# One block for the first two projections and all first loads, the samples' softmax moved into the second projection, and neighbouring blocks of a decoder step folded

## The edit

- The loads of constants, of x and of the first two weight blocks, `qkv` and `rwkv` stand in one `nc.Block`; the large constant table is loaded last.
- The samples' softmax (`SampleSoftmax`) works on the scores where they are, without the way through DRAM: its sums follow the first block product of `rwkv`, its spread over the pages (`spread`) the second.
- In `block_product` a block that isn't a stage's first runs in three passes over its tiles, and waits for `wlo` only at the third.
- The blocks around the store of `shift`, the first value pages, the chunks' memsets, the store of the RWKV state, the loads of the memory and the samples' state, the stores of `mk` and `mv`, and the resets before `wo` and `co` go into their neighbours.

```diff
-        with nc.Block() as block:
-            @block.sync
-            def _(sp):
-                sp.dma_start(vt[:, :], vec).then_inc(const_in, 16)
-                sp.dma_start(cn[:, :], con).then_inc(const_in, 16)
-                sp.dma_start(raw[:, 0, :], w[0, :, :]).then_inc(raw_in[0], 16)
-                sp.wait_ge(const_in, 32)
-            @block.tensor
-            def _(pe):
-                pe.sem_inc(pe_done, 2)
-            @block.vector
-            def _(dve):
-                dve.sem_inc(out_done, 2)
...
             def block_product(pe, g, j, u, first=False, sums=False, batch=None):
-                pe.wait_ge(wlo_done, g + 1)
+                pe.wait_ge(whi_done, g + 1)
                 pe.wait_ge(out_done, j + 1)
-                for k in range(KT):
-                    if first:
+                pairs = ((whi, ah), (whi, al), (wlo, ah))
+                by_tile = [(wt, at, k) for k in range(KT) for wt, at in pairs]
+                by_pass = [(wt, at, k) for wt, at in pairs for k in range(KT)]
+                for step, (wt, at, k) in enumerate(by_tile if first else by_pass):
+                    if first and step % 3 == 0:
                         pe.wait_ge(lo_done, k + 1)
-                    ks = slice(k * 128, k * 128 + 128)
-                    for wt, at in ((whi, ah), (whi, al), (wlo, ah)):
-                        for i, (a, m) in enumerate(spans):
-                            mm = pe.matmul(bank[2 * u + i][:, 0:m], wt[:, u, ks], at[:, k, a:a + m],
-                                           start=(k == 0 and wt is whi and at is ah),
-                                           stop=(k == KT - 1 and wt is wlo))
-                    if batch is not None and k % 4 == 2:
-                        paged.product(pe, batch, k // 4)
-                    if sums and k == 11:
+                    if step == (0 if first else 2 * KT):
+                        pe.wait_ge(wlo_done, g + 1)
+                    for i, (a, m) in enumerate(spans):
+                        mm = pe.matmul(bank[2 * u + i][:, 0:m], wt[:, u, k * 128:k * 128 + 128], at[:, k, a:a + m],
+                                       start=(step == 0), stop=(step == 3 * KT - 1))
+                    if batch is not None and step % 12 == 8:
+                        paged.product(pe, batch, step // 12)
+                    if sums and step == 38:
                         pe.wait_ge(added, KT - 1)
                         sum_squares(pe, stat[1][:, 2, :])
...
+                    if soft:
+                        weight_hi(act, whi, g0 + 2, 0, h0 + 1)
+                        soft.exps(act)
+                        weight_hi(act, whi, g0 + 3, 1, h0 + 1)
+                    with act.Fori(2 if soft or (stat and not squared) else 1, n // 2) as t:
...
+                    if tail:
+                        tail.reset(dve)
+                    if dve_begins:
+                        dve_begins(dve)
...
+                    if soft:
+                        soft.pairs(dve)
+                    def turn(t, pages, soft=None):
                         for u in range(2):
+                            if soft and u:
+                                soft.softmax(dve)
...
+                    if soft:
+                        turn(0, False, soft)
+                        soft.weights(dve)
+                    with dve.Fori(1 if soft else 0, min(tp, n // 2 - 1)) as t:
...
+                        if soft:
+                            (soft.sums, soft.spread)[u](pe)
...
+            def pairs(self, dve):
+                q4, qs, tmp = self.q4, self.qs, self.tmp
+                dve.memset(q4[:, :, :, :], 0.0).then_inc(self.q4_ready, 1)
+                dve.tensor_tensor(tmp[:, 0:1], V("lam_q"), V("lam_k"), ALU.mult).then_inc(self.ready.sem, 1)
+                dve.wait_ge(self.ready.sem, self.ready.at("prod"))
+                dve.tensor_scalar(tmp[:, 1:3], C("two"), tmp[:, 0:1], None, ALU.mult).then_inc(self.ready.sem, 1)
+                dve.wait_ge(self.samp_in, 16)
+                dve.wait_ge(self.q4_ready, 1)
...
+            def sums(self, pe):
+                pe.wait_ge(self.ready.sem, self.ready.at("rhs"))
+                pe.matmul(ps[:, 7, 0:2], C("ones"), self.tmp[:, 1:3], start=True, stop=True).then_inc(self.ready.sem, 1)
+                pe.wait_ge(self.q4_ready, 7)
+                pe.matmul(ps[:, 4, 0:1], self.prod[:, :, :, :, :].rearrange("p a b c d -> p (a b c d)"), C("ones")[:, 0:1],
+                          start=True, stop=True).then_inc(self.S.sem, 1)
+            def exps(self, act):
+                S = self.S
+                act.wait_ge(self.ready.sem, self.ready.at("sum"))
+                act.activation(lam_e, ps[:, 7, 0:2], ACT.Exp).then_inc(self.ready.sem, 1)
+                act.wait_ge(S.sem, S.at("nm"))
+                act.activation(self.sc, self.sc, ACT.Exp, bias=self.nm, scale=0.125, accum_out=self.part).then_inc(S.sem, 1)
+                act.wait_ge(S.sem, S.at("exp"))
+                act.activation(self.enew, self.snew, ACT.Exp, bias=self.nm, scale=0.125).then_inc(S.sem, 1)
+            def softmax(self, dve):
+                S, ready, tmp = self.S, self.ready, self.tmp
+                def did(ins, name):
+                    ins.then_inc(S.sem, 1)
+                    dve.wait_ge(S.sem, S.at(name))
+                dve.wait_ge(S.sem, S.at("snew_mm"))
+                did(dve.tensor_copy(self.snew, ps[:, 4, 0:1]), "snew")
+                did(dve.reduce_max(self.m1, self.sc, AX.X), "m1")
+                did(dve.tensor_tensor(self.m1, self.m1, self.snew, ALU.max), "m")
+                did(dve.tensor_scalar(self.nm, self.m1, -0.125, None, ALU.mult), "nm")
+                dve.wait_ge(ready.sem, ready.at("exp"))
...
+                dve.wait_ge(S.sem, S.at("enew"))
+                did(dve.tensor_tensor(self.part, self.part, self.enew, ALU.add), "tot")
+                did(dve.reciprocal(self.inv, self.part), "inv")
...
+                did(dve.tensor_scalar(self.comb_n[:, :], self.comb[:, :], self.enew, None, ALU.mult), "cmb_n")
+            def spread(self, pe):
+                S = self.S
+                pe.wait_ge(S.sem, S.at("cmb_n"))
+                pe.matmul(ps[:, 4, 64:128], C("ones"), self.comb_n[:, :], start=True, stop=True).then_inc(S.sem, 1)
+                for half in range(2):
+                    for g in range(8):
+                        pg = half * 8 + g
+                        mm = pe.matmul(ps[:, 5 + half, g * 64:g * 64 + 64], self.sc[:, pg * PAGE:pg * PAGE + PAGE], self.comb[:, :],
+                                       start=True, stop=True)
+                    mm.then_inc(S.sem, 1)
+            def weights(self, dve):
+                S = self.S
+                dve.wait_ge(S.sem, S.at("ws_mm1"))
+                for half in range(2):
+                    dve.tensor_copy(self.ws[:, 8 * half:8 * half + 8, :].rearrange("p a b -> p (a b)"), ps[:, 5 + half, :]).then_inc(S.sem, 1)
+                dve.tensor_tensor(self.ov[:, :, :], self.qs[:, 16:24, :].rearrange("p h b -> p b h"),
+                                  ps[:, 4, 64:128].rearrange("p (b h) -> p b h", h=DA_HEADS), ALU.mult).then_inc(S.sem, 1)
...
+                            pool.dma_start(qs[:, :, :], qkv[:, :, SEQ:TOK].rearrange("k p n -> p k n")).then_inc(samp_in, 16)
...
-                    project("rwkv", RWK0, PROJ_T, ah, al, whi, wlo, SPANS, evac_shift, extra=save_scores, dve_first=scores_saved)
                     with nc.Block() as block:
                         @block.sync
                         def _(sp):
+                            sp.dma_start(vt[:, :], vec).then_inc(vt_in, 16)
+                            sp.dma_start(raw[:, 0, :], w[0, :, :]).then_inc(raw_in[0], 16)
+                            for k in range(0, KT, 4):
+                                sp.dma_start(x[:, k:k + 4, :], xt[k:k + 4, :, :].rearrange("k p n -> p k n")).then_inc(x_in[k // 4], 16)
+                            sp.dma_start(raw[:, 1, :], w[1, :, :]).then_inc(raw_in[1], 16)
+                            sp.dma_start(cn[:, :], con).then_inc(cn_in, 16)
+                        @block.scalar
+                        def _(act):
+                            act.wait_ge(vt_in, 16)
+                        @block.vector
+                        def _(dve):
+                            dve.sem_inc(out_done, 2)
+                            dve.memset(p[:, 0:1], 0.0).then_inc(p_zero, 1)
+                            dve.wait_ge(p_zero, 1)
+                            dve.wait_ge(vt_in, 16)
...
+                        project("qkv", QKV0, 24, ah, al, whi, wlo, SPANS, evac_qkv, x, "g_mix", (rstd, sq), store_qkv, x_in, paged=keys, block=block)
+                        project("rwkv", RWK0, PROJ_T, ah, al, whi, wlo, SPANS, evac_shift, block=block, soft=soft)
+                        @block.sync
+                        def _(sp):
+                            sp.wait_ge(sh.sem, PROJ_T * 6)
```

(138 more changed lines are left out.)

157 lines of the change are left out of this document (49 added, 108 removed).

## What the kernel has to compute

```python
h = rmsnorm(x, norm_mix_g)
pin = h @ w_in                        # [RWKV-7 r,k,v and loras: 26 tiles | attention q,k,v: 24 tiles]
y_r, S_new = rwkv7(pin[RWKV], shift, state)           # 16 heads of 64, delta rule over the tokens
w = softmax(q0 k0) - lam * softmax(q1 k1)             # 8 heads; the samples see 2048 cached tokens
y_d = rmsnorm(w @ v, subln_g)                         # samples: caches of keys and values in pages
mk, mv = rmsnorm(mem) @ w_ck, rmsnorm(mem) @ w_cv     # 256 memory tokens
x = x + concat(y_r, y_d) @ w_o
x = x + (softmax((rmsnorm(x) @ w_cq) mk) mv) @ w_co
f = rmsnorm(x)
y = rmsnorm(x + (silu(f @ w_gate) * (f @ w_up)) @ w_down)
```

## The kernel as it stood

| | |
|---|---|
| median of 3 runs | 3841.84 us (3839.49 to 3847.5) |
| profiled execution | 3844.14 us, span 3842.4 us |
| TensorE, matmul | 3487.6 us busy, 91% of the span |
| VectorE, ScalarE | 1591.8 us (41%), 958.6 us (25%) |
| granted TensorE clock | 0.959 on average |
| first matmul | at 17.88 us, all of it idle before |
| the scalar engine's first block of `whi` | at 12.82 us |
| first of 4 loads of x issued | at 6.53 us |

### One profiled run, no edit

The page is one execution under the profiler, slowest core; times in us unless marked ns, Lnnn a source line. Parts: engine busy times, 40 slices in busy tenths (PEclk is TensorE's granted clock), DMA queues, the critical chain, the costliest instruction groups (busy, mean ns, idle before and its releaser), DMA issues. The chain is left out here.

```text
span 3842.4 us, 80852 instructions
## 1 busy us (share of the span) xinstructions
PE 3487.6 (91%) x34315; PEld 3321.3 (86%) x34315; DVE 1591.8 (41%) x2387; ACT 958.6 (25%) x1224; POOL 60.7 (2%) x86
## 2 busy tenths in 40 slices
PE   7999999686588679899988999999999999999997
PEld 7999999554477577799965999999999999999997
DVE  4222334354666576433213334333344334343335
ACT  3110111134344434223113232112211212211213
POOL 0000000000001000000000000000000000000000
PEclk9999999798799889999999999999999999999999
DMA  4698222595000244422265222222222222222222
GB/s 169 260 352 326 99 97 88 192 404 228 1 0 0 99 167 143 176 97 78 87 263 197 91 84 88 95 93 89 89 89 99 89 89 89 89 95 94 88 89 88
DMA packets 100593, 494.72 MB, mean 129 GB/s; under 512 B 14130, under 2 KB 18484, under 8 KB 64052
## 3 DMA queue, kind: packets, MB, share of 16 engines
q1 hardware_dynamic: 95380, 473.82, 33.2%
q0 software_dynamic: 5024, 18.03, 1.2%
HBM read 471.30 MB, written 20.50 MB: 128 GB/s over the span
## 5 line engine op out<-in xcount | busy, mean ns | idle before, releaser
L2257 PE MATMUL ps<-hf_hi,whi_f 128*128 128x260 f32 x2816 | 568.9, 283 | 19.0 <-issue 9.6
L2257 PE MATMUL ps<-hf_hi,wlo_f 128*128 128x260 f32 x2816 | 568.7, 284 | 0.0
L2257 PE MATMUL ps<-hf_lo,whi_f 128*128 128x260 f32 x2816 | 567.9, 283 | 0.0
L191 ACT ACTIVATE whi_f<-raw 128x2048 fp32r<-128x2048 f32 x132 | 252.8, 1915 | 958.7 <-PE ps L2257 957.6
L2257 PEld LDWEIGHTS ps<-hf_hi,whi_f 128*128 128x128 f32 x2816 | 435.5, 189 | 21.5 <-issue 16.0
L2257 PEld LDWEIGHTS ps<-hf_hi,wlo_f 128*128 128x128 f32 x2816 | 435.4, 189 | 0.0
L2257 PEld LDWEIGHTS ps<-hf_lo,whi_f 128*128 128x128 f32 x2816 | 434.3, 189 | 0.0
L195 DVE TENSOR_TENSOR wlo_f<-raw,whi_f 128x2048 fp32r<-128x2048 f32 x132 | 302.6, 2293 | 148.1 <-ACT whi_f L191 148.1
L282 PE MATMUL ps<-h_hi,whi_a 128*128 128x260 f32 x1600 | 328.6, 287 | 32.7 <-DVE h_lo L364 17.9
L282 PE MATMUL ps<-h_hi,wlo_a 128*128 128x260 f32 x1600 | 324.3, 284 | 0.0
L282 PE MATMUL ps<-h_lo,whi_a 128*128 128x260 f32 x1600 | 324.1, 284 | 0.0
(11 more groups left out here) (377 smaller groups left out, 5295.1 us busy)
## 6 DMA issues: line engine op xcount, KB each, us to landing
raw<-w SPq DMA_DIRECT2D x262, 1024.0 KB, 4.8
bulk<-kc SPq DMA_DIRECT2D x128, 512.0 KB, 6.0
page_ring<-vc SPq DMA_DIRECT2D x128, 512.0 KB, 5.8
mem_ring<-mkc SPq DMA_DIRECT2D x8, 2048.0 KB, 18.2
mem_ring<-mvc SPq DMA_DIRECT2D x8, 2048.0 KB, 11.5
qkv<-ev_a POOLq DMA_DIRECT2D x24, 260.0 KB, 2.3
qkv_head<-qkv SPq DMA_DIRECT2D x8, 780.0 KB, 7.3
bulk<-xt SPq DMA_DIRECT2D x4, 1040.0 KB, 8.7
```

The costliest lines, as they stand in the source:

```text
L191: act.activation(whi[:, u, :], raw[:, u, :], ACT.Copy).then_inc(whi_done, 1)
L2257: mm = pe.matmul(ps[:, 2 * u + s, 0:m], wt[:, wslot, kcol:kcol + 128], t[:, k, a:a + m], start=(first and wt is whi and t is th), stop=(la ...
```

## Measured

Faster: a run takes 1.4% less time than it did.

The new kernel takes 3789.66 us (median of 4, 3785.66 to 3793.5) against 3843.95 us of the kernel before beside it: a ratio of 0.986, 95% interval 0.9848 to 0.9872. It is faster by 54 us, where 66 us were forecast; the time lies inside the range of 3758 to 3797 us. The profiled execution took 3790.81 us, with a span of 3789.1 us. The engines do the same work as before: the head of the page after.

What follows compares the result with a forecast made beforehand. TensorE, 91% busy, was taken to bound the kernel, with gains only from idle stretches between stages. The terms 7 + 11 + 19 + 11 + 8 + 7 + 3 sum to 66 us, giving 3776 us, 3758 to 3797 us in 8 of 10 cases.

Steps and rivals of the forecast that it cites:

- The start and the first projection: Before the first matmul, x requested at once saves about 5 us; in the first projection, early rounded weights save perhaps 2 us.
- The second projection's first product: After the barrier it waited 11.6 us for weights; in one block both slots refill during the last products, saving 11 us.
- The softmax: Between second projection and attention, 39 us shrink to about 13 us, saving 26 us; the spread inside the projection costs 5 us.
- The attention gives back 2 us: In the DMA-bound attention, first pages no longer load under the softmax, so 2 us of the gain may be lost.
- The memory keys: Of 21.5 us ahead of the stage about 11 us go; inside, passes hide most low-weight waits, saving 8 us.
- The output projection: Ahead of this stage, the wait for stores and the reset block leave the 15.50 us of idle time, saving about 7 us.
- The memsets and the last attention projection: The chunks' memsets and the reset before the last attention projection give 3 us.

## Review

### Why the prediction was right in its direction and 12 us too high

**Main cause.** The new kernel is 54 us faster because TensorE no longer idles at the seams between stages, and because a product block may start on its high (rounded) weights alone and comes to the low ones last. The two traces show the first part: between the last product of the second projection and the first transpose of the attention lay 40 us and now lie 9 us (31 us less); the 11.6 us ahead of the second projection's first product are gone; ahead of the memory keys TensorE idles 10.2 us instead of 21.5 us; and the first matmul comes 5.9 us sooner. TensorE's busy time is the same (3487.6 us before and 3485.2 us now). Of these seams only the softmax's was put back in a run: with the softmax again in a block of its own between the stages the kernel took 3801.0 us; the others are read from the two traces alone. The second part was measured alone: with the products back in the old order, each block waiting for its low weights, the new kernel took 3806.4 us instead of 3789.7 us, so some 15 us of the 54 are its share. Against these stands a loss: the attention, from its first transpose to its last product with a value page, grew from 179.8 to 194.9 us. Most of that is SyncE standing still at the turns of its loop of loads: with SyncE's code moved by 43 instructions that do nothing, the stage took 183.0 us and the kernel 3775.2 us.

**The start and the first projection, 7 us forecast: right.** The first projection's last evacuation lies 6.9 us sooner, at 373.2 us instead of 380.1 us; 5.9 us of it stand at the first matmul already (5 forecast), 1.0 us came inside the projection (2 forecast).

**The second projection's first product, 11 us: right.** TensorE goes on without a wait that shows: the second projection's first product lies at 373.0 us instead of 391.7 us, so the lead grows from 6.9 to 18.7 us.

**The softmax, 26 us saved less 5 us for the spread over the pages: low by 2 us.** 31.0 us went, as 9.0 us and not 13 us stayed between the last product and the attention's first transpose. But the charge of 5 us was too small: with the softmax put back between the stages the second projection took 298.4 us instead of 306.2 us, so it costs 7.8 us. The spread itself takes 3.7 us instead of 7.0 us, at a granted clock of 1.00 instead of 0.50. Beside it TensorE waits 1.9 us for the softmax's operands, and what I had left out are the products behind that wait, at a lower clock (0.69 from 387 to 392 us), where 32 took 5.5 us and not 4.0 us. Net it is 23.2 us, where 21 us were forecast. The forecast also had nothing for the second projection's own length: without the softmax in it it is 3.8 us shorter than before (298.4 against 302.2 us).

**The attention gives back 2 us: the step that failed.** It gave back 15.1 us. The cause isn't what I had named. I had argued that the first value pages used to land under the softmax, and that a stage with a DMA share of 1.00 would ask for this time back. This part is small: with the pauses removed the stage took 183.0 us against 179.8 us, so it costs 3.2 us. With TensorE held back by 15 us ahead of the stage, by 16 products whose result is unused, while pages landed, it made up 4 us. The other 12 us are a stall of SyncE. At both turns back of its loop of loads 7.6 to 7.7 us passed from a load of heads to the next page, against 3.4 to 4.3 us in the runs without the stall. The pages in the ring of eight ran out, and TensorE waited for the next ones one by one: 2.4, 1.0 and 1.8 us from 750 to 757 us behind the first pause, 0.8, 2.0, 0.9 and 1.0 us from 801 to 809 us behind the second. The pauses alone are 7.8 us longer than in the kernel without them; the rest of the 12 us lies in the loads around them. 43 instructions that do nothing, put where SyncE is idle, took the pauses away and brought the kernel to 3775.2 us, with 6 packets of code fetched in the stage instead of 16; the loop written out, with 8 packets, brought it to 3777.3 us. Between the new kernel and the one with 43 instructions more lie 14 us; between two kernels measured together, one with the pauses (256 instructions that do nothing, 3787.7 us) and one without (the loop written out), lie 10 us. So the stall costs the change 10 to 14 us, about the distance between the 66 us forecast and the 54 us measured. That one term fills the whole distance is luck: the others are off by up to 6 us each, and cancel. The Trainium skill, in "Runtime: NRT & Kernel Launch", section "Instruction fetch mechanics", says that a branch taken to code outside the two pages held must wait until the page is fetched; the 16 and 6 packets and the pauses agree, with three packets in each long pause and none at the same turn (735 to 745 us) of the kernel with 43 instructions more. What stays open is where it strikes: with the loop moved to the same instruction of SyncE's code in both kernels, it stalled in the new one (3787.7 us) and didn't in the kernel before (3844.2 us, against 3845.5 us unmoved), so counting instructions in steps of 256 or 512 didn't foretell it.

**The memory keys, 11 us for the seam and 8 us inside: right, and a little high.** The lead over the kernel before grew by 11.3 us from the end of the chunks (31.4 us) to the stage's first product, and by 6.4 us from there to the memory values. VectorE ends the stage with its own chain for the samples' state, whose last step starts at 1380.5 us, when TensorE has had no product since 1375.1 us: the wait behind the products grew from 8.9 to 12.5 us, and takes back part of what the passes give.

**The output projection, 7 us: wrong, 0.8 us came.** I took the idle time for the waits and the reset that the change removes. The traces have VectorE idle for 8.0 us across this seam before and for 7.6 us now, from the last work of the old block to the first of the next. With the last store of the memory values moved from GpSimd to SyncE TensorE's idle time stayed (13.35 us of idle time against 14.05 us), with the loads of x moved there instead it grew (15.16 us). What fills the seam stays open.

**The memsets and the last attention projection, 3 us: low.** The lead grew by 0.8 us in the chunks and by 6.1 us from the output projection to the product behind cross attention. The last matmuls of cross attention took 7.0 us instead of 8.6 us, and TensorE's idle time ahead of the next stage, where the removed reset stood, fell from 7.1 to 6.2 us; the cause of the rest stays open. The feed-forward part then ends with 2.1 us less lead than it began with; its work didn't change, and the stage took 1559.0 to 1566.4 us in the other runs (1564.1 us here, 1562.0 us before).

### What to carry to other kernels

A seam between two stages is worth what its waits in the trace say only as far as the wait is one that the change removes: the softmax's seam gave 31 us, the output projection's 0.8 us of 7. Check the stage behind it too; where that stage's loads used the pause, part goes back (here 3 to 4 us). If a stage with unchanged work grows after an edit elsewhere, look at the engine that issues the transfers for gaps at the turns of its loops, and compare the packets of its instruction queue, before blaming bandwidth. A loop of loads whose turns show such gaps, and that turns only a few times, can be written out (10 to 12 us here); a few instructions that do nothing, put ahead of it, are a cheap test.

### What the runs showed of the hardware that was not expected

- 43 instructions without work, on SyncE ahead of its loop of loads, made the kernel 14 us faster: 16 packets of code (0.13 MB) in the attention became 6 (0.05 MB).
- Each of the two turns back of that loop kept SyncE from issuing for 4 us more (7.7 against 3.7 us), while the transfers already issued ran out (the DMA share was 0.84 and 0.77 in the two pauses); in one run, with the softmax put back, for 9.1 and 10.0 us.
- The same 32 matmuls with 64 columns took 7.04 us behind idle time, at a granted clock of 0.50, and 3.74 us between two products, at 1.00.
